# Latents turned by VectorE in 32 x 32 blocks and transfers between partitions, in a two-layer hybrid model kernel

## The diff under test

The transposes leave TensorE, and their copies leave ScalarE. VectorE turns 32 x 32 blocks of half a sample's latents (8 pages) in two instructions into `blocks` (in `scr`), and 16 transfers from SBUF to SBUF, 32 partitions and 64 KB each, bring them to the right partitions in one of the two weight slots of `ring`. SyncE issues those of each first half; ScalarE issues those of each second half, up to three behind each of its first six squares. A turn waits until the transfers of the half before it have landed, because `blocks` is single. Latents get a third buffer in `pt`. The rotary scores are 8 matmuls with 32 stationary columns in place of 8 with 128; VectorE turns them in one instruction. The probabilities' exponentials are 16 small ones in place of one. The first two weight chunks of the output projection load only when the last samples' keys are done, and the loops over samples are unrolled.

```diff
+SPREAD_STEPS, SPREAD_START = (0, 1, 2, 3, 4, 5), (2, 2, 3, 3, 4, 4)
+TURN_AHEAD = {4: 0, 5: 1}
+TURN_START = {1: (1, 0), 2: (1, 1), 10: (2, 0), 11: (2, 1), 14: (3, 0), 15: (3, 1)}
+TURN_STEPS = {5: (2, 0), 6: (2, 1), 13: (3, 0), 14: (3, 1)}
...
+        latb = [lat0, lat1, lat2]
+        blocks = scr[:, 0:SLOT].rearrange("p (j g b) -> p j g b", j=8, g=8)
+        latT = [ring[:, s, :].rearrange("p (c i w n) -> p c w i n", c=2, i=4, w=2) for s in range(2)]
...
+        def spread_part(n, i, q):
+            to = ring[32 * q:32 * q + 32, n % 2, :].rearrange("p (c i n) -> p i c n", c=2, i=4)
+            return to[:, i], blocks[32 * i:32 * i + 32].rearrange("p (c q) g b -> p q c (g b)", c=2)[:, q]
...
+            def spread(l, n):                      # SyncE
+                sp.wait_ge(*turned(l, 2 * n + 2))
+                if n < 2:
+                    sp.wait_ge(*pj_mm(l, TILE_ORDER.index(31 + 2 * n) + 1))
+                else:
+                    sp.wait_ge(*k_mm(l, 8 * (n - 1)))
+                for i in range(4):
+                    for q in range(4):
+                        sp.dma_start(*spread_part(n, i, q)).then_inc(latT_in[n % 2].sem, 16)
...
+                for b in range(NB):                # SyncE
...
+                    if b + 1 < NB:
+                        load_states(l, b + 1, (b + 1) % 2, (b + 1) // 2)
+                        spread(l, 2 * b + 2)
...
             def keys(l, b, u, g):                  # TensorE
-                pe.wait_ge(*t_sb(l, 8 * b + (g + 1)))
+                if g % 4 == 0:
+                    pe.wait_ge(*latT_in[g // 4](l, 16 * 16 * (b + 1)))
...
+            def rotary(l, b, u):
+                pe.wait_ge(*kr_in[u](l, 16 * 16 * (b // 2 + 1)))
+                pe.wait_ge(*rot_out(l, b))
+                for half in range(2):
+                    r = slice(ROPE * half, ROPE * (half + 1))
+                    for c in range(4):
+                        last = mm(ps[32 * c:32 * c + 32, 5 + half, 0:256], qrs[r, b, :], kr[r, u, c::4, :],
+                                  start=True, stop=True)
+                last.then_inc(rot_mm.sem, 1)
...
                 for g in range(8):
-                        turn(l, b, u, g + 1)
...
+                    if g == 1:
+                        rotary(l, b, u)
+                    if g == 3 and not b:
+                        no_context(l)
+                    if g == 5 and b:
+                        context(l, b - 1, 1 - u)
                     keys(l, b, u, g)
...
-            def copy_pair(l, b, g):                # ScalarE
...
+            def exps(l, b, u, q):
...
+                for g in range(4):
+                    fn(to[:, g], by_page[32 * g:32 * g + 32, q], ACT.Exp, scale=MLA_SCALE)
...
+            def sample(l, b):
...
+                for j in range(PAGES):
+                    square(l, b, j, u)
+                    steps = SPREAD_STEPS if b else SPREAD_START
+                    if j == steps[0]:
+                        act.wait_ge(*turned(l, 4 * b + 4))
+                        act.wait_ge(*k_mm(l, 16 * b))
...
+                    for part in range(16):
+                        if steps[part // 3] == j:
+                            act.dma_start(*spread_part(2 * b + 1, part // 4, part % 4)).then_inc(latT_in[1].sem, 16)
+                    if 5 <= j < 9 and b:
+                        exps(l, b - 1, 1 - u, j - 5)
...
+            def turn(l, n, part):                  # VectorE
+                b, half = n // 2, n % 2
+                if not part:
+                    dve.wait_ge(*(lat_high if half else lat_low)[b % 3](l, 16 * 8 * (b // 3 + 1)))
+                    if n:
+                        dve.wait_ge(*latT_in[(n - 1) % 2](l, 16 * 16 * ((n - 1) // 2 + 1)))
+                first = 8 * half + 4 * part
+                nc.vector.transpose(blocks[:, :, 4 * part:4 * part + 4, :].rearrange("p j g b -> p g j b"),
+                                    latb[b % 3][:, first:first + 4, :].rearrange("p g (j a) -> p g j a", j=8)
+                                    ).then_inc(turned.sem, 1)
...
+            def sample(l, b):
...
                 for j in range(PAGES):
                     key_sum(l, b, u, j)
+                    if j == 3:
+                        rotary_turn(l, b)
...
+                    steps = TURN_STEPS if b else TURN_START
+                    if j in steps and b + 1 < NB:
+                        turn(l, 2 * b + steps[j][0], steps[j][1])
```

More of the change, by code:

```diff
@@ L106 @@
 S_BANK = (0, 1, 6)
+LOADS = tuple(len(range(i, NB, 3)) for i in range(3))
+SPREAD_STEPS, SPREAD_START = (0, 1, 2, 3, 4, 5), (2, 2, 3, 3, 4, 4)
+TURN_AHEAD = {4: 0, 5: 1}
+TURN_START = {1: (1, 0), 2: (1, 1), 10: (2, 0), 11: (2, 1), 14: (3, 0), 15: (3, 1)}
+TURN_STEPS = {5: (2, 0), 6: (2, 1), 13: (3, 0), 14: (3, 1)}
 class Signal:
@@ L264, in build @@
         rows_saved = sig("rows_saved", 16)
-        lat_low = [sig("lat0_low_in", 16 * 8 * 4), sig("lat1_low_in", 16 * 8 * 4)]
+        lat_low = [sig(f"lat{i}_low_in", 16 * 8 * LOADS[i]) for i in range(3)]
         kr_in = [sig("rotary0_in", 16 * 16 * 4), sig("rotary1_in", 16 * 16 * 4)]
-        lat_high = [sig("lat0_high_in", 16 * 8 * 4), sig("lat1_high_in", 16 * 8 * 4)]
+        lat_high = [sig(f"lat{i}_high_in", 16 * 8 * LOADS[i]) for i in range(3)]
+        turned, latT_in = sig("blocks_turned", 4 * NB), [sig(f"latT{i}_in", 16 * 16 * NB) for i in range(2)]
         mk_in, mv_in, rows_in = sig("memk_in", 16 * NB), sig("memv_in", 16 * NB), sig("rows_in", 16 * NB)
@@ L418, in _ @@
                 sp.dma_start(one("o_n", l), A1[0:1, 1024:1536]).then_inc(fin_saved.sem, 16)
+                places = places_of(l, 1)
                 sp.wait_ge(*fin_saved(l, 48))
-                load_values(l, 0)
                 load_latents(1, places)
[L422 to L437, removed]
+                for b in range(NB):
+                    if b + 2 < NB:
+                        places = places_of(l, b + 2)
+                    if b + 1 < NB:
+                        load_states(l, b + 1, (b + 1) % 2, (b + 1) // 2)
+                        spread(l, 2 * b + 2)
+                    if b:
+                        sp.wait_ge(*cx_mm(l, b))
+                    else:
+                        sp.wait_ge(*k_red(l, 9))
+                    load_values(l, b)
+                    if b + 2 < NB:
+                        load_latents(b + 2, places)
+                    if b + 1 < NB:
+                        load_rows(l, b + 1)
                 sp.wait_ge(*ns_in(l, 1))
@@ L505, in _ @@
                 pool.wait_ge(pages_in.sem, 16)
[L506 to L510, removed]
+                for at in range(12, AT_OUT):
+                    in_chunk(l, at)
                     if 15 <= at < 19:
@@ L525, in _ @@
                         load_rotary(b + 2)
-                for m in range(2, OUT_TILES):
+                for m in range(OUT_TILES):
                     out_chunk(l, m)
@@ L690, in by_feature @@
                 last.then_inc(cr_mm.sem, 1)
-            def sample(l, b, u, before, pages_now, pages_next):
-                if before is not None:
+            def sample(l, b):
+                u = b % 2
+                if b:
                     pe.wait_ge(*mx_in(l, b - 1))
                 pe.wait_ge(*q_in(l, b + 1))
-                pe.wait_ge(*kr_in[u](l, 16 * 16 * pages_now))
                 for g in range(8):
-                    if g == 3:
-                        pe.wait_ge(*lat_high[u](l, 16 * 8 * pages_now))
-                    if g < 7:
-                        turn(l, b, u, g + 1)
[L703 to L706, removed]
+                    if g == 1:
+                        rotary(l, b, u)
+                    if g == 3 and not b:
                         no_context(l)
-                    if g == 4 and before is not None:
-                        context(l, before, 1 - u)
+                    if g == 5 and b:
+                        context(l, b - 1, 1 - u)
                     keys(l, b, u, g)
@@ L966, in _ @@
                 pe.wait_ge(*fin_out(l, 1))
[L968 to L975, removed]
+                for b in range(NB):
+                    sample(l, b)
                 pe.wait_ge(*mx_in(l, NB))
@@ L1090, in save_states @@
                                   ).then_inc(st_saved[u].sem, 16)
[L1092 to L1104, removed]
+            def sample(l, b):
+                u = b % 2
+                if b:
+                    save_states(l, b - 1, 1 - u)
+                    key_roots(l, b - 1, 1 - u)
+                for j in range(PAGES):
[4 more added lines that the diff above has]
+                        act.wait_ge(*k_mm(l, 16 * b))
+                        if not b:
+                            act.wait_ge(*pj_mm(l, TILE_ORDER.index(33) + 1))
+                    for part in range(16):
[3 more added lines that the diff above has]
+                        exps(l, b - 1, 1 - u, j - 5)
             nc.scalar.preload_act_table_set(LN_EXP)
             act.sem_inc(pj_act.sem, 1)
```

(49 more changed lines are left out.)

76 lines of the change are left out of this document (32 added, 44 removed).

## What the kernel has to compute

```python
past_lat = cache_mla_latent[l, page_table].reshape(bs, past_len, KV_RANK)   # 8 x 2048 x 256
k_nope = rms_norm(jnp.einsum('bkr,rhd->bkhd', all_lat, lp['w_uk']), lp['kn_nope_g'])   # 4 heads x 128
yc = mla_attention(q_nope, q_rope, pos, k_nope, all_kr, all_lat, k_pos, lp['w_uv'])
# scores = (q_nope . k_nope + q_rope . k_rope) * scale, softmax over positions, context = probs @ all_lat
```

## Baseline

| | before |
|---|---|
| time, median of 3 | 1344.62 us |
| profiled execution's span | 1343.0 us |
| TensorE busy (matmul) | 1278.3 us, 95% |
| VectorE busy | 601.4 us, 45% |
| ScalarE busy | 429.1 us, 32% |
| key matmuls, line 659 | 470.6 us, 2048 passes |
| latent transposes, line 646 | 83.0 us, 512 passes |
| copies of transposed latents, line 1061 (ScalarE) | 76.1 us, 128 |
| sums of squares, line 1331 (VectorE) | 170.9 us, 256 |
| latent loads | 256 of 128 KB, 3.2 us from issue to landing |

### Profiler output for the unedited kernel

One profiled execution on the slowest core, in us unless ns is written; L12 is line 12 of the kernel. 1 busy time (PEld: TensorE's weight loads), 2 busy tenths in 40 slices (PEclk: granted clock), 3 DMA queues, 4 the chain that ended last, 5 costly groups with the idle time before them and its releaser, 6 DMA issues.

```text
span 1343.0 us, 22139 instructions
## 1 busy us (share of the span) xinstructions
PE 1278.3 (95%) x6876; PEld 1059.5 (79%) x6876; DVE 601.4 (45%) x1329; ACT 429.1 (32%) x1031; POOL 241.4 (18%) x442
## 2 busy tenths in 40 slices
PE   7999999799999999999999999988998999999897
PEld 6876877688788888877888867766787888888685
DVE  2252125445555555562223601435374555555612
ACT  2221125124344444431013212422443444444300
POOL 1110041001132233300111102400102333321010
PEclk9999899899999999998999989989998999999999
DMA  6665332236155555502467544303452444444142
GB/s 216 171 217 152 138 111 66 81 94 221 52 174 168 172 172 172 172 17 94 142 198 212 182 161 124 100 23 112 147 183 86 162 156 160 155 161 154 33 130 91
DMA packets 91032, 185.73 MB, mean 138 GB/s; under 512 B 16635, under 2 KB 52260, under 8 KB 86966
## 3 DMA queue, kind: packets, MB, share of 16 engines
q1 hardware_dynamic: 60710, 104.48, 23.4%
q0 software_dynamic: 25632, 71.85, 17.8%
q10 hardware_dynamic: 4608, 8.39, 1.7%
HBM read 170.74 MB, written 13.93 MB: 138 GB/s over the span
## 4 chain that ended last, share of the span: by engine, by line
PE 83%; issue 5%; DVE 4%; DMA 3%; SPq 1%; ACT 1%; POOLq 1%; DVEq 1%; POOL 0%; ACTq 0%; PEldq 0%
PE ps L659 25%; PE ps L559 22%; PE ps L1001 9%; PE ps L646 4%; PE ps L677 2%; PE ps L752 2%; PE ps L760 2%; PE ps L593 2%; PE ps L798 1%; DMA ring<-in_weights 1%; DMA states<-in_mlC 1%; PE ps L585 1%; PE ps L637 1%; PE ps L874 1%; SPq L311 1%
## 5 line engine op out<-in xcount | busy, mean ns | idle before, releaser
L659 PE MATMUL ps<-wk,scr 128*128 128x258 f32 x2048 | 470.6, 383 | 0.0
L659 PEld LDWEIGHTS ps<-wk,scr 128*128 128x128 f32 x2048 | 381.1, 191 | 53.7 <-issue 3.3
L559 PE MATMUL ps<-uT,ring 128*128 128x264 f32 (+1 forms) x1344 | 308.7, 393 | 1.9 <-DVE uT L1477 0.9
L559 PEld LDWEIGHTS ps<-uT,ring 128*128 128x128 f32 (+1 forms) x1344 | 249.2, 191 | 54.2 <-issue 8.1
L1331 DVE TENSOR_REDUCE ssq<-scr 128x4 f32<-128x512 f32 x256 | 170.9, 682 | 163.0 <-ACT scr L1071 162.3
L454 POOL DMA_DIRECT2D ring<-in_weights x122 | 65.3, 536 | 631.6 <-PE ps L559 378.2
L1071 ACT ACTIVATE scr<-ps 128x512 f32<-128x512 f32 x256 | 151.7, 593 | 2.3 <-DVE ssq L1331 2.3
L502 POOL DMA_DIRECT2D kr<-in_krope x256 | 135.0, 528 | 88.6 <-issue 75.7
L1068 ACT ACTIVATE raws<-ps 128x4 f32<-128x4 f32 x256 | 44.2, 173 | 292.1 <-PE ps L659 292.1
L1001 PE MATMUL ps<-pt,ring 128*128 128x264 f32 x512 | 119.0, 396 | 4.4 <-DVEq L1786 4.4
L1001 PEld LDWEIGHTS ps<-pt,ring 128*128 128x128 f32 x512 | 99.8, 196 | 22.3 <-DVEq L1786 4.7
(11 more groups left out here) (325 smaller groups left out, 1255.7 us busy)
## 6 DMA issues: line engine op xcount, KB each, us to landing
ring<-in_weights POOLq DMA_DIRECT2D x120, 512.0 KB, 4.1
lat<-in_lat SPq DMA_DIRECT2D x256, 128.0 KB, 3.2
rows<-rowscr SPq DMA_DIRECT2D x16, 1024.0 KB, 7.5
lat<-in_weights SPq DMA_DIRECT2D x8, 1024.0 KB, 4.9
kr<-in_krope POOLq DMA_DIRECT2D x256, 32.0 KB, 2.1
uT<-in_memv SPq DMA_DIRECT2D x16, 512.0 KB, 5.5
uT<-in_memk SPq DMA_DIRECT2D x16, 512.0 KB, 5.9
states<-in_ssm SPq DMA_DIRECT2D x16, 256.0 KB, 4.0
```

The costliest lines, as they stand in the source:

```text
L559: last = mm(ps[part, bank, 0:T], w[:, k, 0:ROPE] if m == KR else w[:, k, :], u3[:, k, :], start=k == 0, stop=k == KT - 1)
L659: last = mm(ps[:, 1 + 2 * (j % 2) + half, 0:258], latT[:, g % 2, q, c, :], wk[:, 2 * c + half, at:at + 258], start=c == 0, stop=c == 1)
```

## On the chip

Slower: a run takes 4.3% more time than it did.

The changed kernel takes 1402.59 us (median of 4 runs, 1399.92 to 1405.98) beside 1344.32 us for the kernel before in the same comparison: a ratio of 1.0433, with an interval of 1.0409 to 1.0457. It is 58 us slower; 1304 us was forecast.

What follows compares the result with a forecast made beforehand. TensorE was taken to bound the sample stage: 1344.6 us, less 62 us of TensorE work saved, plus 21 us of new stalls, gave about 1304 us, range 1272 to 1350.

Steps and rivals of the forecast that it cites:

- the term for what others take back: Sample stage, other engines and transfers: 1.3 us of new stalls per sample, 21 us in all, taken off TensorE's saving.
- What bounds the stage: Sample stage: TensorE sets the pace, busy all 60.00 us of the stretch; VectorE (34.05 us) and ScalarE (26.63 us) follow.
- TensorE saves 3.9 us a sample, 62 us in all: Sample stage: transposes and old rotary products cost 4.9 us a sample, new rotary products about 1.0; 62 us over 16 samples.
- VectorE has room, and a turn costs 1.22 us: VectorE per sample: 19.3 us of work plus four turns at 1.22 us and one at 0.69, about 25 of 30 us.
- An issue costs 0.35 us: ScalarE's queue: a 64 KB transfer issues in 0.35 us; three, score copy and square make about 1.8 us per page against 1.74.
- Only ScalarE's side was priced: The stall estimate of 1.3 us a sample counted ScalarE's 16 issues over six pages and the landing of the last transfer.
- The last transfer lands 3 us after its issue: Issued after square 5, landing about 3 us later; TensorE wants it for page 8, some 3.5 us after page 5.
- The slower way: ScalarE's 16 issues at 0.78 us cost 12.5 us; 7 us a sample lost against 3.9 saved, about 1394 us; slower 0.17.

## Looking back

### Why the prediction was wrong

The cause of the slowdown from 1344.3 to 1402.6 us is the 32 transfers per sample between partitions: their issuing, their late landing, and the order in which the queues do them. Without any of them the kernel took 1312.0 us, so they take back 91 us (88 by the ratios to the kernel before, which was measured anew each time). Added one by one: SyncE's sixteen bring it to 1360.9 us (49 us), ScalarE's sixteen with almost no bytes to 1366.8 (6 us), their bytes to 1402.6 (36 us). SyncE's bytes cost nothing beside ScalarE's small ones: with 32-byte segments on both queues it took 1368.3 us. These parts hold in this order of adding; they are not independent.

**The step that failed** is the term for what others take back, 1.3 us of new stalls a sample or 21 us in all. It measured 91 us. It priced ScalarE's issues and landing alone and put SyncE's sixteen issues at nothing, which cost 49 us, and it left out the first sample of each layer. A second step failed beside it: the 62 us of TensorE's time that the change frees were taken as gained in full, and without any transfers only some 30 us were.

Nearly all of the 91 us lie in the first seven samples of each layer. Both layers together, from the first score copy of sample 0 to that of sample 7, in us:

| kernel | length | TensorE busy | TensorE idle | busy at the lower clock |
|---|---|---|---|---|
| before | 501.8 | 494.5 | 7.2 | 8.9 |
| changed, no transfers | 471.5 | 444.4 | 27.1 | 13.6 |
| changed | 563.2 | 481.1 | 82.2 | 49.5 |

The table shows a price that neither the prediction nor the experiments looked for: with transfers TensorE is not only idle 55 us longer, it also works 37 us longer at the same products. For 49.5 us of its work the granted clock was at its lower level, 1.2 GHz, against 13.6 us without transfers. At half speed half of such time is lost, so about 18 us of the 91 are the clock's (an estimate from these two figures). The slow stretches followed waits: behind one of 2.19 us for a transfer sixteen passes took 5.43 us instead of 3.65. The remaining part of the 37 us is not explained; the ends of matmuls in the trace are modelled, and where TensorE is fed late this may count waiting as work.

- **What bounds the stage** (TensorE sets the pace): right for the kernel before, and nearly so without transfers, where TensorE had one gap of 0.50 to 0.75 us in a middle sample. Wrong for the changed kernel, in which TensorE was busy 53.57 of 60 us.
- **TensorE saves 3.9 us a sample, 62 us in all**: the work saved was right in size (494.5 less 444.4 us over fourteen samples is 3.6 each), its worth was not. The rotary products took 0.66 us, not 1.0. But without any transfers samples 1 to 6 of a layer fell only from 36.1 to 32.9 us, 3.2 us, with a gap of some 0.6 us in TensorE's timeline where it waits for the small exponentials; and the first samples of the two layers grew from 34.5 to 38.2 and 38.6 us. In all the change was worth 30 us without its transfers (1341.5 to 1312.0 in one comparison), not 62.
- **VectorE has room, and a turn costs 1.22 us**: 1.235 us, right. VectorE was busy 37.24 of 60 us.
- **An issue costs 0.35 us**: too low by almost half. It cost 0.63 us on ScalarE and 0.70 on SyncE, and neither 32-byte segments nor half as many segments made it cheaper. Three behind a page made 2.05 to 2.33 us per page instead of the 1.8 forecast. The row that was read for it, eight latent loads in 3.97 us, has another shape, and even its 0.50 us was marked down without a row that shows it. Yet this price alone is not the miss: ScalarE's issues with almost no bytes cost a net 6 us, since 6.6 us more in each first sample stand against about 1 us less in each of the others.
- **Only ScalarE's side was priced**: SyncE's sixteen issues were left out of the sum, and they cost 49 us, 14 of them in the two first samples and 34 in samples 1 to 6. One single buffer of turned blocks makes a chain: turn, 10.2 to 11.6 us of issuing, 2.1 us to land, next turn, the same on the other queue for the other half. Before the second sample TensorE waited 10.75 us for it in one piece; turning four pages earlier there gave back 12 us over both layers. The first samples, which the sum did not look at, hold 35 of the 58 us lost.
- **The last transfer lands 3 us after its issue**: ScalarE's landed in 4.2 us (median), SyncE's in 2.1. That ScalarE's go out while latents and rows are in flight is a likely reason, not a shown one. With the same bytes sent where no one waited for them the kernel took 1379.5 us: about 23 of the 36 us are waits for the landing and about 13 the load, each uncertain by some 7 us.
- **The slower way** (an issue of 0.78 us, about 1394 us) came within 9 us of the result and had a chance of 0.17. It named issuing and late landing, but on ScalarE alone, and put 7 us on every sample, where samples 1 to 6 lost 5.4 us against the kernel without transfers (38.3 less 32.9) and the first ones of a layer 13.6. That its total came so near is in part luck.

That order decides, and not the number of bytes, is shown by four versions that share all transfers out over both queues and differ in the order of SyncE's work and in where VectorE does its memory scores and first update: 1432.7, 1371.7, 1347.2 and 1328.5 us, with the same bytes. The last is 1.1% under the kernel before (ratio 0.9890, 0.9871 to 0.9909), with the DMA engines busy 0.86 of a middle stretch, where they were busy 0.74 in the changed kernel. It had the second half's transfers first in a sample, before the latents, page lookups when nothing waited behind them, softmax steps late, and rows in time for VectorE. Which of these is worth how much was not taken apart.

One thing stays open. GpSimd's all-reduce over partitions, which the exponentials wait for, took 7.3 to 7.8 us from the second time in a layer on in the kernel before, 7.3 to 7.7 without transfers between partitions, and up to 12.85 us in the changed kernel. GpSimd's timeline of the kernel before, and behind it that of the changed kernel:

```profile
1127.24 0.39 POOL L522 PARTITION_ALL_REDUCE sm<-sm  x1 [7.37 <-issue]
```

The changed kernel:

```profile
1179.10 0.39 POOL L549 PARTITION_ALL_REDUCE sm<-sm  x1 [11.65 <-issue]
```

(The trace shows only its last 0.39 us as busy; the rest stands as idle time before it.) Before, no transfer was in flight meanwhile; after, 276 GB/s were. So the transfers stretch it, but at 292 GB/s of other traffic (32-byte segments on ScalarE) it took 8.1 us, so it isn't the load as such. Loading the rows earlier did not shorten it. What stretches it was not found. It matters: in the kernel without ScalarE's transfers the all-reduce took up to 12.76 us, pages 5 and 6 lay 5.30 us apart, and so a part of SyncE's 49 us went this way. Moving its users two pages later brought only 6 us, because the late landing lay behind it.

### What to carry to other kernels

Price a transfer by the queue that issues it, at the cost of one of the same kind, and add up every issuing queue's whole order of work: sixteen small transfers here were 10 to 12 us of a queue, whatever their bytes. Where a buffer is single, write down the chain of fill, issue, landing and use for a whole period and for the first one, and compare it with the time of the engine that is to be freed. Waits of TensorE can cost more than their length, so compare its busy time for the same products, and the granted clock, before and after. When a queue is nearly full, try its order before giving up the change: the same bytes ran 104 us apart (1432.7 to 1328.5).

### What the runs showed of the hardware

- A transfer from SBUF to SBUF over 32 partitions took about 0.63 us of ScalarE's queue with 64 segments of 1 KB, of 32 bytes, or 32 segments of 2 KB. A 128 KB latent load over 128 partitions took SyncE's queue 0.50 us in the kernel before (3.97/8) and 0.57 us in the changed one (9.13/16). While both queues issued at the same time, SyncE's eight took 0.71 us each (5.68/8), beside 0.70 alone (11.24/16). The Trainium skill, Perfetto Trace Analysis, section on the DMA instruction with HWDGE, says that the two queues share one descriptor generator and that the reported length contains the wait for its lock; here no such wait shows.
- ScalarE's activations go on while its queue issues: the square ran from 1168.12 to 1168.71 us beside issues that began at 1168.10. What an issue delays is the next instruction's start.
- Sixteen page lookups hold SyncE about 9 us, 0.56 us each: between the issue of the rows, which ends at 1169.46 us, and the next one at 1178.44. In the last round of a layer, which has no lookups, the same two issues follow each other within 0.1 us. The Trainium skill, DMA: Bandwidth & Descriptors, section on latency and other measured facts, gives about 600 ns as the floor of a `tensor_load`; the trace agrees if these lookups are such loads.
- Segments of 2 KB instead of 1 KB between partitions changed the time by 5 us (1397.4 beside 1402.6, intervals of the ratios overlapping, so not clear of the noise). The same page, in its section on why small descriptors are slow, excepts SBUF to SBUF transfers; the run agrees, for these two sizes.
- Behind waits of TensorE the granted clock was at times at its lower level, 1.2 GHz: behind one of 2.19 us sixteen f32 passes took 5.43 us instead of 3.65, with 0.54 of the full clock granted from 1145 to 1147 us. Over the first seven samples of both layers TensorE worked 49.5 us at that level in the changed kernel, 13.6 us without transfers and 8.9 us in the kernel before.
